# A streaming-encoder trunk on eight cores: pairs of weight blocks as two transfers of 64 partitions

## The diff under test

A pair of blocks is issued as two transfers, one for partitions 0 to 63 and one for 64 to 127, each with 64 rows of 8 KB; both add 16 to the semaphore of the place. `LOADS`, the number of transfers waited for, counts 2 for each pair. The order, the places, the layout in HBM and the single blocks are as they were.

```diff
-LOADS = [sum(PLACE[n] == PLACE[b - (b in SECONDS)] and n not in SECONDS for n in range(b + 1)) for b in range(N_BLOCKS)]
+LOADS = [sum(2 if n + 1 in SECONDS else 1 for n in range(b + 1) if PLACE[n] == PLACE[b - (b in SECONDS)] and n not in SECONDS)
+         for b in range(N_BLOCKS)]
...
                 wait_left_by_mixer(b)
                 wait_left_by_mixer(b + 1)
-                sp.dma_start(raw_two(b), weights[b:b + 2, :, :].rearrange("n p c -> (n p c)")
-                             .rearrange("(p c) -> p c", p=P)).then_inc(raw_loaded[PLACE[b]], 16)
+                two = weights[b:b + 2, :, :].rearrange("n p c -> (n p c)").rearrange("(p c) -> p c", p=P)
+                for rows in (slice(0, P // 2), slice(P // 2, P)):
+                    sp.dma_start(raw_two(b)[rows, :], two[rows, :]).then_inc(raw_loaded[PLACE[b]], 16)
```

## The computation

```python
D_MODEL, SEQ, DEPTH, CHUNK, D_FF = 1024, 512, 2, 64, 2816

def swiglu(x, w_gu, w_down):
    g, u = jnp.split(x @ w_gu, 2, axis=-1)
    return (jax.nn.silu(g) * u) @ w_down

for layer in range(DEPTH):                      # x, weights: float32
    h = h + 0.5 * swiglu(rmsnorm(h, ffn_norm[layer, 0]), ffn_w_gu[layer, 0], ffn_w_down[layer, 0])
    hn = rmsnorm(h, mix_norm[layer])
    if layer < N_A_LAYERS:
        h = h + rg_lru_block(hn, ...)           # conv, gates, linear recurrence over the sequence
    else:
        h = h + swa_sink_attention(hn, k_band, v_band, valid, ...)   # window of 128 frames
    h = h + 0.5 * swiglu(rmsnorm(h, ffn_norm[layer, 1]), ffn_w_gu[layer, 1], ffn_w_down[layer, 1])
    if layer == N_A_LAYERS - 1:
        k_band, v_band, valid = shared_kv(h, kv_norm, w_kv, pos)
return rmsnorm(h, final_norm)
```

## Baseline

| | us |
|---|---|
| median of 3 runs | 759.02 |
| lowest and highest | 758.7, 760.75 |
| the profiled execution's own time | 759.47 |
| its span on the slowest core | 757.6 |
| spans of the eight cores | 753.8 to 757.6 |
| TensorE busy within the span | 741.4 |
| chain that ended last: TensorE / DMA | 91% / 5% |

### One profiled run, no edit

The page is one execution under the profiler, slowest core; times in us unless marked ns, Lnnn a source line. Parts: engine busy times, 40 slices in busy tenths (PEclk is TensorE's granted clock), DMA queues, the critical chain, the costliest instruction groups (busy, mean ns, idle before and its releaser), DMA issues.

```text
span 757.6 us, 8172 instructions; the slowest of 8 cores (753.8 to 757.6 us)
## 1 busy us (share of the span) xinstructions
PE 741.4 (98%) x3222; PEld 509.2 (67%) x3222; DVE 312.6 (41%) x422; ACT 259.2 (34%) x352; POOL 176.7 (23%) x84
## 2 busy tenths in 40 slices
PE   8999999999999999999999999999999999999985
PEld 6888788888888888888887445788643343643441
DVE  4765213344211433433467967988212121412101
ACT  5643223232212232233523994787200000320020
POOL 0154454445443544444423000000001000000000
PEclk9999999999999999999999999999999999999999
DMA  8994332232323221001498979999999999999993
GB/s 266 329 330 157 119 123 100 84 112 83 112 84 111 84 101 38 1 1 55 122 329 286 323 233 337 347 303 342 338 342 325 338 340 342 334 343 342 338 333 121
DMA packets 36629, 165.76 MB, mean 219 GB/s; under 512 B 4080, under 2 KB 4464, under 8 KB 27760
## 3 DMA queue, kind: packets, MB, share of 16 engines
q1 hardware_dynamic: 36080, 164.77, 65.1%
q10 hardware_dynamic: 512, 0.47, 0.3%
HBM read 164.96 MB, written 0.26 MB: 218 GB/s over the span
## 4 chain that ended last, share of the span: by engine, by line
PE 91%; DMA 5%; DVE 2%; ACT 1%; issue 0%; SPq 0%; DVEq 0%
PE bank L1572 17%; PE bank L1574 17%; PE bank L1573 17%; PE bank L1657 10%; PE bank L1679 9%; PE bank L1666 5%; DMA raw_act<-weights_dram 4%; PE bank L1737 4%; PE bank L1705 2%; PE bank L1696 2%; PE bank L1699 2%; PE bank L1775 1%; DMA raw_low<-weights_dram 1%; PE bank L1752 1%; PE bank L1777 1%; PE bank L1612 1%
## 5 line engine op out<-in xcount | busy, mean ns | idle before, releaser
L1572 PE MATMUL bank<-hg_hi,w_hi 128*128 128x512 f32 x384 | 150.0, 391 | 0.0
L1574 PE MATMUL bank<-hg_hi,w_lo 128*128 128x512 f32 x384 | 149.5, 389 | 0.0
L1573 PE MATMUL bank<-hg_lo,w_hi 128*128 128x512 f32 x384 | 149.5, 389 | 0.0
L555 POOL TENSOR_TENSOR w_lo<-raw_low,w_hi 128x1024 fp32r<-128x1024 f32 x30 | 74.6, 2487 | 131.8 <-ACT w_hi L716 131.8
L555 POOL TENSOR_TENSOR w_lo<-raw_first,w_hi 128x1024 fp32r<-128x1024 f32 (+1 forms) x30 | 69.8, 2328 | 85.8 <-ACT w_hi L716 85.8
L1573 PEld LDWEIGHTS bank<-hg_lo,w_hi 128*128 128x128 f32 x384 | 72.1, 188 | 15.2 <-issue 0.2
L1574 PEld LDWEIGHTS bank<-hg_hi,w_lo 128*128 128x128 f32 x384 | 72.1, 188 | 15.0
L1572 PEld LDWEIGHTS bank<-hg_hi,w_hi 128*128 128x128 f32 x384 | 72.1, 188 | 15.0 <-issue 0.2
L1109 DVE TENSOR_TENSOR tmp<-bank,norms 128x512 f32<-128x512 f32 x44 | 30.0, 690 | 108.1 <-PE bank L1574 108.1
L686 POOL TENSOR_TENSOR rs<-mean_sq,minus_half 128x1 f32<-128x1 f32 x6 | 5.7, 956 | 273.5 <-DVE mean_sq L1402 273.5
L1572 PE MATMUL bank<-act_hi,w_hi 128*128 128x512 f32 x176 | 68.7, 390 | 0.4 <-DVE act_lo L1178 0.4
(11 more groups left out here) (273 smaller groups left out, 1044.5 us busy)
## 6 DMA issues: line engine op xcount, KB each, us to landing
raw_low<-weights_dram SPq DMA_DIRECT2D x66, 512.0 KB, 10.5
raw_hg<-weights_dram SPq DMA_DIRECT2D x20, 1024.0 KB, 13.8
raw_low<-weights_dram SPq DMA_DIRECT2D x18, 1024.0 KB, 20.4
raw_act<-weights_dram SPq DMA_DIRECT2D x15, 1024.0 KB, 18.5
raw_ring<-weights_dram SPq DMA_DIRECT2D x24, 512.0 KB, 11.7
raw_first<-weights_dram SPq DMA_DIRECT2D x22, 512.0 KB, 3.2
raw_more<-weights_dram SPq DMA_DIRECT2D x19, 512.0 KB, 7.3
raw_act<-weights_dram SPq DMA_DIRECT2D x17, 512.0 KB, 8.1
```

Of the source, the lines that this page charges most:

```text
L555: unit.tensor_tensor(lo[:, cols], raw(b)[:, cols], hi[:, cols].bitcast(F32), ALU.subtract).then_inc(done, 1)
L1572: nc.tensor.matmul(dst, hi, x_hi[:, k, :], start=(k == 0), stop=False)
L1573: nc.tensor.matmul(dst, hi, x_lo[:, k, :], start=False, stop=False)
L1574: mm = nc.tensor.matmul(dst, lo, x_hi[:, k, :], start=False, stop=(k == k_tiles - 1))
```

## On the chip

The kernel now needs 14.9% more time.

The changed kernel takes 872.64 us (median of 4 runs, 867.32 to 880.1) against 759.33 us for the kernel before (four runs now, one more than in the table before): 1.149 times as long, 95% interval 1.144 to 1.154. That is 113 us more. On another chip the same kernel took 873.52 us (median of 4 runs), and the ratio there is 1.129 (1.127 to 1.132). Medians are over all runs, while ratios and their intervals leave out runs in a slower state (the cores of one die over 1% longer at a lower clock, or the run over 1.5% above the fastest of its kernel), so that a ratio can differ from the quotient of two medians.

What follows compares the result with a forecast made beforehand. The prediction took the weight transfers to set the pace in the last 340 us, with TensorE busy almost throughout, and summed 759 us before + 53 us of crowding - 10 us of lead = 802 us, range 757 to 885.

Steps and rivals of the forecast that it cites:

- Where the change acts, the transfers set the pace: In the last 340 us, DMA at share 1.00 and 340 to 341 GB/s paces the kernel; a slower stream is paid in full.
- Twice as many issues and transfers cost nothing on the path: In the weight stream, issues double to 138 but cost nothing, as SyncE issues well ahead of use.
- Engines crowd on half of the write side: In the pair loads, sixteen engines crowd on half the memory's write side unless some work on the other half transfer.
- The crowding is a quarter of the full price, 53 us of 213: For the 72.3 MB of pairs, crowding was put at a quarter of 213 us, adding 53 us.
- the full price: For the 72.3 MB of pairs, total crowding would halve the 340 GB/s rate and add 213 us.
- The quarter: Share of the 213 us taken for the pair stream, a guess between perfect overlap and total crowding: 53 us.
- About 10 us of lead are taken off: In the weight stream, the lead of transfers over use was to absorb about 10 us of the added time.
- The rival: In the deep queue, engines drift onto different halves, the stream keeps 340 GB/s, 759 us; within 0.3% was given 0.20.

## Review

### Why the prediction had the direction and missed the size

The main cause of the measured 113 us: a load that writes only neighbouring partitions, 0 to 63 or 64 to 127, goes more slowly. A row of 8 KB then takes about 600 ns in the median at first in place of 309, and in the mean 612 in place of 387 (slowest core of the kernel after, 600 to 660 us). The stream of weights sets the end of this kernel and fell from 340 to about 210 to 260 GB/s. What shows it is the same split with even and odd partitions: 138 transfers, 64 rows of 8 KB each, 760.65 us against 761.58 before, no difference. That the sixteen DMA engines then share only half of the ways into SBUF is the reading that fits all runs; no record shows the ways themselves.

- **Where the change acts, the transfers set the pace.** Right. Before, two stretches of 60 us ran at 340 and 341 GB/s with a DMA share of 1.00. After, 26% of the chain that ended last is DMA, in place of 5%.
- **Twice as many issues and transfers cost nothing on the path.** Right to within 0.35%. With each pair as two transfers of all 128 partitions, one for each block with rows of 4 KB, the kernel took 764.53 us, 1.0035 times the kernel before (1.001 to 1.006).
- **Engines crowd on half of the write side.** Right as the mechanism, as far as the runs can tell. With the reads taken from every second row of HBM and the writes left on the two halves the kernel was still slow, 861.49 us in one run against 764.83 before; with the writes spread and the same reads it took 760.65 us. Neither the source nor the number of rows decides, but the place of the partitions.
- **The crowding is a quarter of the full price, 53 us of 213.** This is the step that failed. The last block landed 118 us later (at 748.4 us before and 866.6 after), more than twice the 53 us. Both factors of the term were off, and in opposite directions.
  - **The quarter** rested on the hope that engines soon work on different halves. At first nothing of this shows: in the first 40 us of the steady run of pairs the median 8 KB row took 598 ns, mean of the cores, 1.9 times 309. The rows get faster only slowly: 240 to 280 us later the mean is 503 ns, on the best core 414, on the worst 572. When every second pair sent its upper half first, so that a lead has to be longer to help, the rows stayed at 590 ns and the kernel took 894.8 to 915.7 us against 862.8 to 882.2 for the changed one on the same chip.
  - **The full price**, half the rate or 213 us, was too high. The slowest stretches of 60 us ran at 209 and 211 GB/s, 0.61 and 0.62 of 340 and not 0.5. For 72.3 MB at 210 GB/s that is about 131 us more (an estimate from these rates), and the 118 us are nine tenths of it. An estimate from the rows says why: 8 KB in 309 ns are 26.5 GB/s for one engine and 424 for sixteen, of which the stream got only 340; half of 424 is 212, close to what was measured. The kernel with the upper half first in every second pair agrees: its rows hardly get faster, and it cost 130 to 151 us over the kernel before on its chip (764.83 us).
  - **The single blocks** were put at nothing. Their 4 KB rows lie in the same queue and slowed too, from a mean of 193 to 337 ns from 600 to 660 us on the slowest core of the profiled run. On that core, from 410 us on, they took 29 us more for each engine and the 8 KB rows 102 us more.
- **About 10 us of lead are taken off.** Wrong too, though smaller. Before, the last matmuls already followed on the landing of the last block; a stream that sets the end has no lead to give. The 30.06 us in the chain, which the forecast called a wait, run from the issue of that block to its landing, and TensorE was busy for 26.7 of the last 37 us (720 to 757) of the kernel before. The lead only delayed the time when TensorE began to stand still, to just after 600 us, while the stream had been slow since the stretch from 480 on.
- **The rival: engines drift apart and the time stays at 759 us.** The rows do get faster, as a drift would have it, but too slowly. With the upper half first in every second pair the kernel was 32 us slower (lowest runs) to 38 us slower (medians) than the changed one, so that is about what the gain is worth. Cores on which the rows sped up more ended sooner, which goes with the spread from 829.5 to 878.3 us for the same bytes and the same code.

The stated range, 757 to 885 us, held the 872.64 us, near its upper end. The Trainium skill, "SBUF — State Buffer", section "Door 1: The DMA port swizzle", has 196 GB/s for 64 partitions and 328 for 128, a ratio of 0.60. The trace agrees where the stream is slowest: 209 GB/s after against 340 before, 0.61. By that ratio for all of the 72.3 MB the forecast would have been near 890 us (an estimate from that section's figures), closer than the 802 us that were forecast. That the rows get faster with time goes the right way for the rest; the rest was not measured by itself. The same section says that partitions 0 to 31 reach as many ports as 0 to 63. The one run with each pair as four transfers of 32 neighbouring partitions agrees: 878.05 us.

What stays open: how the rows of a 64-row transfer are dealt out to the engines, whether it is a drift of the engines that makes the rows faster, and what holds the stream to 340 GB/s before. Even and odd partitions show no crowding at all (309 ns), which fixes that the split is harmless, not how it is made. Nor was it tried whether partitions 0 to 31 with 64 to 95 in one transfer would be free of it.

### What to carry to other kernels

In a stream of loads that sets the pace, don't cut a transfer by neighbouring partitions: each cut into 64 or 32 neighbours made 8 KB rows nearly twice as slow in the median and the stream up to 1.6 times as slow, even though the other half lay right behind it in the same queue. If a transfer has to be cut, cut it along the free dimension (0.35% here) or by even and odd partitions (nothing measurable here). And before sizing such a cost, look at whether the stream already sets the end: then there is no lead to take off. Take the full price from the duration of single rows (half of sixteen engines at 26.5 GB/s is 212 GB/s) and not from half of what the stream reaches (170), and don't count on the engines to part soon.

### What the runs showed of the hardware

- The median 8 KB row of the kernel before takes 309 ns on every core in each 40 us from 493 us on. That is 26.5 GB/s for one engine, though sixteen of them together give only 340 GB/s, 21 each: the mean row takes 387 ns (core 5, 600 to 660 us), and about one in ten some 600 or more. So the engines' own pace has room above what the stream gets (424 GB/s by the median row, an estimate), and writing to neighbouring halves cost 38% of the rate (340 to 211 GB/s), not 50%.
- Transfers of all partitions suffer too when they stand in one queue with such halves: 4 KB rows of the single blocks went from a mean of 193 to 337 ns (core 5, 600 to 660 us).
- The slowed rows get faster by themselves, and unevenly: on the fastest core of the changed kernel (829.5 us) the median 8 KB row came down from 588 to 424 ns over 240 us, on the slowest (878.3 us) only from 610 to 549. A kernel whose eight cores ended within 4 us of each other has them 49 us apart.
- TensorE's granted clock fell to 0.75 of full speed, that is 2.4 GHz for part of the time and 1.2 for the rest, in a stretch in which it waited for weights and was busy for 39 of 60 us. It was 1.00 while it was busy all the time, although the stream was slow already; the fall followed the waits.
